# Seven groups of edits around the routing stage of a two-layer decoder trunk, one of them the table of the experts ahead of the token positions

## The chip, the cores and the metric

The kernel runs on one core of a Trainium2 chip. The metric is the device time of one execution in microseconds (us), the median of several runs; smaller is better. The engines named below are PE (TensorE, matmuls and transposes), DVE (VectorE), ACT (ScalarE), POOL (GpSimd) and SP (SyncE, which here only issues DMAs). Each engine runs its own instruction list in order; semaphores tie the lists together.

## What is computed

A trunk of two layers over 256 tokens of width 1024. Layer 0 is windowed attention and a dense SwiGLU; layer 1 is dilated attention and a top-2-of-8 expert SwiGLU. The part of the reference that the change touches most is the end of layer 1:

```python
def moe_swiglu(h, router, w_gate, w_up, w_down):
    logits = jnp.einsum('bsd,de->bse', h, router).astype(jnp.float32)
    vals, idx = lax.top_k(logits, TOP_K)
    gates = jax.nn.softmax(vals, axis=-1)
    combine = jnp.sum(jax.nn.one_hot(idx, N_EXPERTS, dtype=jnp.float32) * gates[..., None], axis=-2)
    y = jnp.zeros_like(h)
    for e in range(N_EXPERTS):
        y = y + combine[..., e:e + 1].astype(h.dtype) * swiglu(h, w_gate[e], w_up[e], w_down[e])
    return y
```

## The kernel before, in words

**Tiling.** The 256 tokens are two tiles of 128 (t = 0 and 1). Weights come in units of 1 MB (128 partitions by 2048 numbers). Every number is split into a high and a low part, so that a product is three matmuls: high by high, high by low, low by high (`three`, L1511 to L1513). SP loads a unit into one of 6 `raw` slots (`load`, L422); ACT makes the high part `whi` (`cut`, L556, 4 slots); DVE subtracts and makes the low part `wlo` (`cut`, L944, and `cut_moe`, L1339, where a fourth slot `under_hn` is used too); PE uses both. DVE's cut frees the `raw` slot: SP's load of unit n+6 waits for DVE's cut of unit n. ACT's cut of unit n+4 waits until PE is done with unit n.

**Stages in order of time.** Memory keys and layer 0's attention (to about 125 us), its dense SwiGLU (to 360), layer 1's input product and attention (to 452), its output product and the routing (452 to 490), and the experts (490 to 1335).

**Dense SwiGLU.** PE runs seven steps. Before the first output product `clear_y` (L1727) writes zeros into the four output banks with four matmuls from a tile `zero`, so that all steps of the loop may add. The two DVE memsets of `zero` (L1210, L1280) serve this and a semaphore.

**Output product of layer 1.** DVE weighs and adds the heads of both tiles (L1263, L1266, L1267, and the memory heads in L1079), then makes the low parts of the transposed rows (`xT_lo`, L983). PE multiplies tile 0 and tile 1 by the two `do` chunks.

**Routing.** For each tile: DVE adds the product to `h`, ACT takes the root mean square (`route_root`), DVE scales (`norm(4, t)`), PE transposes eight blocks (L1534), ACT copies them out (`route_turned`, L771), and PE makes the logits with 16 matmuls of 8 columns (L1847). PE also issues `keep_warm` matmuls (L1518), whose results nobody reads. From the logits DVE ranks the experts of each token, PE counts tokens by five small products (L1853 to L1857), and DVE makes: `one3`, the order of the experts by load (L1330); `pos`, each token's place (L1332, L1333); the picks, 0/1 matrices (`make_pick`, L1344 to L1347); and the table of the experts' numbers `jobs_i` (`expert_numbers`, L1354 to L1357), whose last instruction signals `table_ready`. SP waits for it (L482) before it loads any unit of an expert other than the first one. PE gathers the token rows with 32 matmuls on the picks (`gather`, L1866); ACT copies them out (`gather_out`, L794).

**Experts.** Eight experts run as four pairs, a large one (up to 128 tokens) and a small one (up to 64). A pair is 84 units: a first pass of 8 units (large up and gate, small up and gate), then six steps of 12 units, then 4 units. In the first pair's step 1 PE turns the picks for the later scatter (`put_turned`, L1875 and L1881) and ACT copies them out (`put_out`, L799 and L800). DVE computes the number of pairs (`rest_of_jobs`, L1374 to L1382) between its cuts of the units 7 and 8 of the first pair, and makes the next pair's picks (`build_pick`) after its cut of unit 19. Units are counted from 0 at the start of the first pair below.

The order on every engine is the order in which the code is written; nothing is moved by a scheduler.

Of the kernel before, what the change touches and what calls it, by code (L numbers as in the profile page):

```python
# [21 lines left out]
F32 = mybir.dt.float32  # L22
# [145 lines left out]
def trunk(nc, x, mem, rel_bias_table, mem_norm, norm_mix, norm_ffn, final_norm, swa_w_in, swa_sinks,  # L168
# [16 lines left out]
    with ctx:  # L185
# [42 lines left out]
        with ExitStack() as glu:  # L228
# [10 lines left out]
            zero = sb("zero", [P, 512], F32R, scope=glu)  # L239
# [45 lines left out]
        zero_set, ffn_added = sem("zero_set"), sem("ffn_added")  # L285
# [258 lines left out]
        def _(act):  # L544
# [232 lines left out]
            route_root(0)  # L777
            route_turned(0)
            route_root(1)
# [64 lines left out]
            def experts(pair, first=False, final=False):  # L844
# [16 lines left out]
                low_sums_of(1, pair_unit(pair, 7))  # L861
                small_silu(pair, 0)

                def step(s, begin=False):
# [8 lines left out]
                    if begin:  # L873
                        put_out(pair)
# [53 lines left out]
        def _(dve):  # L928
# [281 lines left out]
            dve.memset(zero[:, :].bitcast(F32), 0.0).then_inc(zero_set, 1)  # L1210
# [51 lines left out]
            for t in range(TILES):  # L1262
                link(dve.tensor_tensor(oraw[:, t, 0:NH, :], oraw[:, t, 0:NH, :],  # L1263
                                       free(sm[:, 96 + 16 * t:97 + 16 * t], (1, NH), (0, HD)), ALU.mult))
                o = oraw[:, t, :, :].rearrange("p i d -> p (i d)")
                link(dve.tensor_tensor(hn[:, t, 0:256], o[:, 0:256], o[:, 256:512], ALU.add))  # L1266
                dve.tensor_tensor(hn[:, t, 0:256], hn[:, t, 0:256], o[:, 512:NH * HD], ALU.add)  # L1267
                memory_out(1, t, hn[:, t, 256:512])
            for t in range(TILES):
                xT_lo(T_CAT1, t)  # L1270
# [9 lines left out]
            dve.memset(zero[:, :].bitcast(F32), 0.0).then_inc(zero_set, 1)  # L1280
            dve.tensor_copy(lower[:, :], ident[:, HALF:P]).then_inc(lower_set, 1)

            def n_lo(t):
# [47 lines left out]
                                   free(job_rank[:, 0:1], (1, NE), (0, NE)), ALU.is_equal))  # L1331
            link(dve.tensor_tensor(place, twice, free(rt[:, 368:369], (NE, 2), (0, NE), (1, NE)), ALU.mult))  # L1332
# [18 lines left out]

            def expert_numbers():

                link(dve.tensor_tensor(number, one3, free(expert_no[:, 0:1], (0, NE), (1, NE)), ALU.mult))  # L1354
                link(dve.tensor_reduce(rt[:, 528:536], number, AX.X, ALU.add))
                dve.tensor_copy(jobs_i[0:1, 2:2 + NE], rt[0:1, 528:536])
                dve.tensor_copy(jobs_i[0:1, 2 + NE:2 + 2 * NE], rt[0:1, 528:536]).then_inc(table_ready, 1)  # L1357
# [71 lines left out]
            def experts(pair, first=False, final=False):  # L1429
# [14 lines left out]
                if first:  # L1444
                    rest_of_jobs()
# [19 lines left out]
                step(1, not first)  # L1465
                if not final:
# [14 lines left out]
            expert_numbers()  # L1481
# [27 lines left out]
        def _(pe):  # L1509
# [213 lines left out]
            def clear_y(tiles):  # L1723

                for t in range(tiles):
                    for b in range(2):
                        pe.matmul(ps[:, B_Y[t][b], :], zero[:, 0:P], zero[:, :], start=True, stop=False)  # L1727


# [56 lines left out]
            pe.wait_ge(zero_set, 1)  # L1786
            clear_y(TILES)
# [3 lines left out]
            with pe.Fori(0, STEPS // 2) as k:  # L1791
                for odd in (1, 0):
                    s, c, even = 2 * k + (2 - odd), FFN0 + 6 * odd, 2 * k + (2 - 2 * odd)
                    products_in(c - 2, even, TILES, s * TILES)
                    unit_out(c + 2, even, dense, 0)
                    for t in range(TILES):
                        hidden_t(t, s * TILES + t)
                    unit_out(c + 3, even, dense, 1)
            for t in range(TILES):
# [201 lines left out]
            def experts(pair, first=False, final=False):  # L2001
# [17 lines left out]
                if not first:  # L2019
# [3 lines left out]
                def step(s, begin=False):  # L2023
# [6 lines left out]
                    if begin:  # L2030
                        if not first:
                            pe.wait_ge(h_added, 4 * pair)
# [39 lines left out]
            pe.wait_ge(zero_set, 2)  # L2072
            pe.wait_ge(lower_set, 1)
            keep_warm(6, 2)
# [34 lines left out]
```

## Time and profile before

| what | us |
|---|---|
| median of 3 runs | 1347.92 |
| lowest and highest run | 1347.65, 1350.37 |
| the profiled execution's own time | 1348.39 |
| its span, from the first to the last instruction | 1346.6 |
| span up to the start of the routing stage | 452 |
| routing stage and output product of layer 1 | 452 to 490 |
| four pairs of experts | 490 to 1335 |

PE is called busy for 98% of the span, DVE for 83%, ACT for 72%. In the experts' stage the 16 DMA engines are busy all the time and move 422 GB/s in most of it. Matmul ends are modelled, so the busy share of PE doesn't tell how far it is from its peak.

### The profile page before, as it was taken

What the parts mean: (1) busy time and instruction counts of PE and PEld (TensorE: products, weight loads), DVE (VectorE), ACT (ScalarE), POOL (GpSimd) and SP (SyncE); (2) the same over time, 40 slices, a digit from 0 to 9 for tenths busy, and PEclk for the clock granted to TensorE, in tenths of its full rate; (3) what the DMA queues carried; (4) which work ended last, traced back from release to release, by engine and by line L of the source; (5) the groups of instructions that cost most, each with busy time, mean ns of one, the idle gap of its engine ahead of it and who ended that gap; (6) DMA issues with size and microseconds to landing.
All of it is one profiled execution on the core that took longest, in us unless ns stands there. A gap on an engine that the chain in (4) does not pass through costs nothing.

```text
span 1346.6 us, 18370 instructions
## 1 busy us (share of the span) xinstructions
PE 1323.5 (98%) x6289; PEld 1047.8 (78%) x6289; DVE 1114.9 (83%) x948; ACT 973.1 (72%) x904; POOL 13.7 (1%) x26
## 2 busy tenths in 40 slices
PE   9999999999999999999999999999999999999997
PEld 7888888888787787777777777777777778777775
DVE  6575544444655779999999999999999999999998
ACT  6555444444454478888898888888888888888886
POOL 1100000000000000000000000000000000000000
PEclk9999999999999989999999999999999999999999
DMA  9823555555361059999999999999999999999994
GB/s 373 315 82 141 210 189 189 189 187 189 125 221 62 18 230 392 421 422 422 421 422 384 423 422 422 421 422 388 410 422 422 421 422 414 388 421 422 422 421 183
DMA packets 61403, 433.28 MB, mean 322 GB/s; under 512 B 7066, under 2 KB 7241, under 8 KB 10032
## 3 DMA queue, kind: packets, MB, share of 16 engines
q1 hardware_dynamic: 59312, 426.80, 78.4%
q0 software_dynamic: 1888, 5.78, 1.4%
q8 instruction: 26, 0.43, 0.1%
q10 hardware_dynamic: 160, 0.14, 0.0%
q14 instruction: 17, 0.14, 0.0%
HBM read 431.60 MB, written 1.09 MB: 321 GB/s over the span
## 4 chain that ended last, share of the span: by engine, by line
PE 65%; DMA 14%; DVE 10%; ACT 6%; issue 5%; ACTq 0%; DVEq 0%; SPq 0%
PE ps L1511 15%; PE ps L1513 15%; PE ps L1512 15%; DMA raw<-in_moe_down 6%; DVE wlo L1339 5%; DMA raw<-in_moe_gate 4%; DMA raw<-in_moe_up 4%; ACT whi L556 3%; PE ps L1938 3%; PE ps L1937 3%; DVE under_hn L1339 3%; PE ps L1952 2%; PE ps L1953 2%; PE ps L1866 1%; PE ps L1635 1%
## 5 line engine op out<-in xcount | busy, mean ns | idle before, releaser
L556 ACT ACTIVATE whi<-raw 128x2048 fp32r<-128x2048 f32 (+1 forms) x403 | 764.7, 1915 | 106.2 <-PE ps L1513 41.6
L1339 DVE TENSOR_TENSOR wlo<-raw,whi 128x2048 fp32r<-128x2048 f32 x249 | 565.2, 2283 | 13.2 <-ACT whi L556 12.5
L1511 PE MATMUL ps<-whi,xx 128*128 128x512 f32 (+1 forms) x880 | 345.2, 392 | 5.3 <-DVE wlo L944 2.4
L1513 PE MATMUL ps<-whi,xx 128*128 128x512 f32 (+1 forms) x880 | 342.1, 389 | 0.0
L1512 PE MATMUL ps<-wlo,xx 128*128 128x512 f32 (+1 forms) x864 | 335.8, 389 | 0.0
L944 DVE TENSOR_TENSOR wlo<-raw,whi 128x2048 fp32r<-128x2048 f32 (+1 forms) x70 | 158.8, 2274 | 88.9 <-PE ps L1513 62.6
L1511 PEld LDWEIGHTS ps<-whi,xx 128*128 128x128 f32 x880 | 165.2, 188 | 46.2 <-DVE wlo L944 3.8
L1339 DVE TENSOR_TENSOR under_hn<-raw,whi 128x2048 fp32r<-128x2048 f32 x84 | 192.0, 2285 | 7.2 <-ACT whi L556 5.8
L1513 PEld LDWEIGHTS ps<-whi,xx 128*128 128x128 f32 x880 | 165.2, 188 | 34.5
L1512 PEld LDWEIGHTS ps<-wlo,xx 128*128 128x128 f32 x864 | 162.2, 188 | 32.4
L1937 PE MATMUL ps<-whi,xx 128*128 128x512 f32 x392 | 155.8, 397 | 0.0
L1511 PE MATMUL ps<-whi,thi 128*128 128x512 f32 x320 | 127.0, 397 | 1.1 <-DVE tlo L1415 0.2
L1513 PE MATMUL ps<-whi,tlo 128*128 128x512 f32 x320 | 125.1, 391 | 0.0
L1512 PE MATMUL ps<-wlo,thi 128*128 128x512 f32 x320 | 124.8, 390 | 0.0
L1937 PEld LDWEIGHTS ps<-whi,xx 128*128 128x128 f32 x392 | 73.7, 188 | 34.4 <-DVE under_hn L1339 0.2
L1938 PE MATMUL ps<-wlo,xx 128*64 128x512 f32 x236 | 93.0, 394 | 0.0
L1953 PE MATMUL ps<-whi,thi 128*128 128x512 f32 x216 | 84.7, 392 | 0.0
L1511 PEld LDWEIGHTS ps<-whi,thi 128*128 128x128 f32 x320 | 60.1, 188 | 17.3 <-DVE wlo L1339 4.9
L1513 PEld LDWEIGHTS ps<-whi,tlo 128*128 128x128 f32 x320 | 60.1, 188 | 13.3
L1512 PEld LDWEIGHTS ps<-wlo,thi 128*128 128x128 f32 x320 | 60.1, 188 | 12.0
L1938 PE MATMUL ps<-under_hn,xx 128*64 128x512 f32 x156 | 61.2, 392 | 0.0
L1953 PEld LDWEIGHTS ps<-whi,thi 128*128 128x128 f32 x216 | 40.6, 188 | 18.3
(259 smaller groups left out, 1184.5 us busy)
## 6 DMA issues: line engine op xcount, KB each, us to landing
raw<-in_moe_up SPq DMA_DIRECT2D x112, 1024.0 KB, 9.4
raw<-in_moe_gate SPq DMA_DIRECT2D x112, 1024.0 KB, 10.0
raw<-in_moe_down SPq DMA_DIRECT2D x112, 1024.0 KB, 9.7
raw<-in_ffn_up SPq DMA_DIRECT2D x14, 1024.0 KB, 4.9
raw<-in_ffn_gate SPq DMA_DIRECT2D x14, 1024.0 KB, 4.8
raw<-in_ffn_down SPq DMA_DIRECT2D x14, 1024.0 KB, 4.8
raw<-in_dil_w_in SPq DMA_DIRECT2D x10, 1024.0 KB, 4.8
raw<-in_swa_w_in SPq DMA_DIRECT2D x4, 1024.0 KB, 19.1
```

The costliest lines, as they stand in the source:

```text
L556: act.activation(whi[:, c % HIS, 0:span(c)], raw[:, c % RAW, 0:span(c)], ACT.Copy).then_inc(hi_ready, 1)
L944: dve.tensor_tensor(wlo[:, c % LOS, 0:n], raw[:, c % RAW, 0:n], whi[:, c % HIS, 0:n].bitcast(F32), ALU.subtract).then_inc(lo_ready, 1)
L1339: dve.tensor_tensor(moe_lo(c), raw[:, c % RAW, :], whi[:, c % HIS, :].bitcast(F32), ALU.subtract)\
L1511: pe.matmul(dst, ahi, bhi, start=start, stop=False)
L1512: pe.matmul(dst, ahi, blo, start=False, stop=False)
L1513: return pe.matmul(dst, alo, bhi, start=False, stop=stop)
L1635: last = pe.matmul(dst, qk[half, pair % 2, qb * P:(qb + 1) * P], qk[half, pair % 2, SEQ:SEQ + nk], start=True, stop=True)
L1866: last = pe.matmul(ps[:, banks[kt], dst], part[:, t, kt * P:(kt + 1) * P], pick[:, t, picks], start=t == 0, stop=t == 1)
L1937: pe.matmul(ps[:, bank, :], both, hi, start=kt == 0, stop=False)
L1938: last = pe.matmul(ps[0:HALF, bank, :], own, lo, start=False, stop=False)
L1952: pe.matmul(ps[0:HALF, B_Y[1][b], :], thi[:, ft, P:P + HALF], moe_lo(c)[:, cols], start=False, stop=False)
L1953: return pe.matmul(ps[:, B_Y[1][b], :], thi[:, ft, P:2 * P], whi[:, c % HIS, cols], start=False, stop=stop)
```

## The change

It is seven groups of small edits:

1. `zero`, its memsets and `clear_y` are gone. The first two steps of the dense loop are written out ahead of the loop, and the first matmul into each output bank starts the sum there.
2. In the output product of layer 1 DVE's `xT_lo` of tile 0 comes ahead of the second addition of tile 1.
3. In the routing ACT does both `route_root` ahead of the first `route_turned`; PE transposes both tiles ahead of the logits, with one run of 12 `keep_warm` matmuls between the two transposes in place of 1, 5 and 1.
4. `expert_numbers` comes right behind `one3`, ahead of `pos` and the picks.
5. PE issues 11 instead of 2 `keep_warm` ahead of the first `gather`.
6. For the first pair, `put_turned` on PE stands ahead of the second `fold` of the first pass, and `put_out` on ACT ahead of `small_silu`, both in place of step 1.
7. `rest_of_jobs` on DVE comes behind step 1 of the first pair.

```diff
-            route_turned(0)
             route_root(1)
+            route_turned(0)
             n_hi(0)
...
                 low_sums_of(1, pair_unit(pair, 7))
+                if first:
+                    put_out(pair)
                 small_silu(pair, 0)
...
-                    if begin:
+                    if begin and not first:
                         put_out(pair)
...
-            dve.memset(zero[:, :].bitcast(F32), 0.0).then_inc(zero_set, 1)
...
+            patterns_added(0)
+            heads_added(0)
+            patterns_added(1)
+            xT_lo(T_CAT1, 0)
+            heads_added(1)
+            xT_lo(T_CAT1, 1)
...
+            expert_numbers()
             link(dve.tensor_tensor(place, twice, free(rt[:, 368:369], (NE, 2), (0, NE), (1, NE)), ALU.mult))
             link(dve.tensor_reduce(pos[:, :, 0:NE], place, AX.X, ALU.add))
...
-                if first:
-                    rest_of_jobs()
                 def step(s, begin=False):
...
                 step(1, not first)
+                if first:
+                    rest_of_jobs()
...
-            expert_numbers()
             cut_upto(MOE0 + 3)
...
-            pe.wait_ge(zero_set, 1)
-            clear_y(TILES)
...
+            dense_steps(0, True)
+            with pe.Fori(1, STEPS // 2) as k:
+                dense_steps(k)
...
-            for t in range(TILES):
-                if t > 0:
-                    keep_warm(B_LG[1], 5)
-                norm_transposed(4, T_ROUTE, t)
-                keep_warm(B_LG[1], 1)
+            norm_transposed(4, T_ROUTE, 0)
+            keep_warm(B_LG[1], 12)
+            norm_transposed(4, T_ROUTE, 1)
+            for t in range(TILES):
                 for kt in range(KT):
...
                 small_in(MOE0 + 7, r, B_GB, 1)
-                if not first:
+                if first:
+                    put_turned(pair)
+                else:
                     scatter(pair - 1, 3)
                 fold(pair, 0, 1)
...
             pe.wait_ge(nlo_ready, 2)
-            pe.wait_ge(zero_set, 2)
             pe.wait_ge(lower_set, 1)
-            keep_warm(6, 2)
+            keep_warm(6, 11)
             gather(0, range(KT), B_X_FIRST)
```

PE in the routing stage, from the end of the output product to the first gather (`mats,hn` are the transposes, `mats` alone the `keep_warm`, `rw,memkv` the logits, `xx,nhi` the first gather). Before:

```order
L1534 MATMUL ps<-mats,hn 128x128 x8
L1518 MATMUL ps<-mats 128x256
L1847 MATMUL ps<-rw,memkv 128x8 x8
L1518 MATMUL ps<-mats 128x256 x5
...
L1857 MATMUL ps<-rt,mats 128x8
L1518 MATMUL ps<-mats 128x256 x2
L1866 MATMUL ps<-xx,nhi 128x192 x2
```

In the changed kernel, the same place:

```order
L1541 MATMUL ps<-mats,hn 128x128 x8
L1525 MATMUL ps<-mats 128x256 x12
L1541 MATMUL ps<-mats,hn 128x128 x8
L1849 MATMUL ps<-rw,memkv 128x8 x16
L1525 MATMUL ps<-mats 128x256 x5
...
L1859 MATMUL ps<-rt,mats 128x8
L1525 MATMUL ps<-mats 128x256 x11
L1868 MATMUL ps<-xx,nhi 128x192 x2
```

The first four rows of the list before occur twice there, once for each tile; now the transposes of tile 1 stand behind 12 dummies, and the logits of both tiles follow each other.

DVE behind `one3` (`pos` are the token positions, `xx<-mats,pos` the picks, `jobs_i` the table). Before:

```order
L1330 TENSOR_TENSOR rt<-rt,mats 128x64
L1332 TENSOR_TENSOR rt<-rt 128x128
L1333 TENSOR_REDUCE pos<-rt 128x2x8
L1344 TENSOR_SCALAR xx<-mats,pos 128x64
...
L1354 TENSOR_TENSOR rt<-rt,mats 128x64
L1355 TENSOR_REDUCE rt<-rt 128x8
L1356 CAST jobs_i<-rt 1x8
```

In the changed kernel:

```order
L1337 TENSOR_TENSOR rt<-rt,mats 128x64
L1341 TENSOR_TENSOR rt<-rt,mats 128x64
L1342 TENSOR_REDUCE rt<-rt 128x8
L1343 CAST jobs_i<-rt 1x8
...
L1347 TENSOR_TENSOR rt<-rt 128x128
L1348 TENSOR_REDUCE pos<-rt 128x2x8
L1359 TENSOR_SCALAR xx<-mats,pos 128x64
```

The four instructions of the table moved from behind the six of the picks to the place right behind `one3`.

## Rows read from the trace of the kernel before

**Rows 1.** stretches: busy PE, PEld, DVE, ACT, POOL; granted clock, DMA share, GB/s

```profile
505.00:530.00 25.00, 23.95 (x114) 17.95 (x113) 24.80 (x23) 21.19 (x20) 0.00 (x0) 1.00 0.99 379
...
560.00:620.00 60.00, 60.00 (x272) 46.63 (x271) 59.68 (x35) 51.84 (x38) 0.00 (x0) 1.00 1.01 422
```

**Rows 2.** timeline 453 to 458 us: start, length, engine, line, operation, idle before

```profile
455.12 0.60 ACT L595 ACTIVATE xx<-ps 128x512 fp32r<-128x512 f32 x1 [5.11 <-PE ps L1534]
...
456.34 0.68 DVE L983 TENSOR_TENSOR xx<-ps,xx 128x512 fp32r<-128x512 f32 x1
...
457.17 0.47 PE L1511 MATMUL ps<-whi,xx 128*128 128x512 f32 x1 [0.85 <-DVE xx L983]
```

**Rows 3.** chain of waits, 448 to 530 us: start, length, what

```profile
468.82 0.87 PE ps L1534 x8
...
470.13 1.77 PE ps L1847 x16
...
471.90 2.26 PE ps L1518 x10
...
483.62 6.78 PE ps L1866 x32
...
521.24 0.79 PE ps L1881 x8
```

**Rows 4.** timeline of DVE around the picks and the table

```profile
481.46 0.22 DVE L1330 TENSOR_TENSOR rt<-rt,mats 128x64 f32<-128x64 f32 x1
...
483.29 0.28 DVE L1347 TENSOR_SCALAR xx<-mats,pos 128x128 fp32r<-128x128 f32 x1
...
483.48 0.21 DVE L1354 TENSOR_TENSOR rt<-rt,mats 128x64 f32<-128x64 f32 x1
...
484.06 0.15 DVE L1357 CAST jobs_i<-rt 1x8 int32<-1x8 f32 x1
```

**Rows 5.** timeline of PE ahead of the first gather

```profile
480.50 1.13 PE L1518 MATMUL ps<-mats 128*128 128x256 f32 x4
```

**Rows 6.** chain of waits, the gather of the second pair

```profile
691.00 0.87 PE ps L1866 x8
```

**Rows 7.** stretches of 1 us, columns as in group 1

```profile
449.00:450.00 1.00, 0.49 (x5) 0.40 (x4) 1.00 (x2) 1.00 (x4) 0.00 (x0) 1.00 0.00 0
...
483.00:484.00 1.00, 0.38 (x2) 0.38 (x2) 0.93 (x7) 0.39 (x2) 0.00 (x0) 0.51 0.00 0
...
489.00:490.00 1.00, 1.00 (x7) 1.00 (x7) 0.86 (x5) 0.81 (x1) 0.00 (x0) 0.57 0.98 401
```

**Rows 8.** timeline of DVE in the first pair

```profile
507.00 0.17 DVE L1374 TENSOR_TENSOR pos<-pos,mats 128x16 f32<-128x16 f32 x1
...
508.52 2.29 DVE L1339 TENSOR_TENSOR wlo<-raw,whi 128x2048 fp32r<-128x2048 f32 x1
...
514.13 2.28 DVE L1339 TENSOR_TENSOR wlo<-raw,whi 128x2048 fp32r<-128x2048 f32 x1
```

**Rows 9.** timeline of PE and ACT in the first pair

```profile
508.98 0.40 PE L1941 MATMUL ps<-whi,xx 128*128 128x512 f32 x1
...
510.87 0.50 PE L1511 MATMUL ps<-whi,xx 128*128 128x512 f32 x1 [0.37 <-DVE wlo L1339]
...
511.03 5.52 ACT L556 ACTIVATE whi<-raw 128x2048 fp32r<-128x2048 f32 x3
...
523.17 0.59 ACT L799 ACTIVATE put<-ps 128x512 fp32r<-128x512 f32 x1
```

**Rows 10.** loads issued in 510:513, then in 539:549, with us to landing

```profile
raw<-in_moe_gate SPq DMA_DIRECT2D x1, 1024.0 KB, 5.5
...
raw<-in_moe_gate SPq DMA_DIRECT2D x2, 1024.0 KB, 7.6
...
raw<-in_moe_down SPq DMA_DIRECT2D x2, 1024.0 KB, 7.1
```

**Rows 11.** timeline of PE ahead of the dense loop

```profile
150.80 0.66 PE L1711 MATMUL ps<-mats,act_h 128*128 128x128 f32 x4 [0.22 <-DVE act_h L1135]
```

More of the change, by code:

```diff
@@ L238, in trunk @@
             ylo = sb("ylo", [P, D], F32R, scope=glu)
-            zero = sb("zero", [P, 512], F32R, scope=glu)
             put = sb("put", [P, 2, SEQ], F32R, scope=glu)
@@ L284, in trunk @@
             sem("g_done"), sem("silu_ready"), sem("act_ready"), sem("t_done"), sem("thi_ready"), sem("tlo_ready"))
-        zero_set, ffn_added = sem("zero_set"), sem("ffn_added")
+        ffn_added = sem("ffn_added")
         xtf_ready, logit_done, top_in, top_exp, rank_in, rank_done, comb_ready, table_ready = (
@@ L777, in _ @@
             route_root(0)
+            route_root(1)
             route_turned(0)
-            route_root(1)
             n_hi(0)
@@ L1261, in _, with patterns_added @@
             memory_weights()
-            for t in range(TILES):
+            def patterns_added(t):
                 link(dve.tensor_tensor(oraw[:, t, 0:NH, :], oraw[:, t, 0:NH, :],
@@ L1266, in _, with heads_added @@
                 link(dve.tensor_tensor(hn[:, t, 0:256], o[:, 0:256], o[:, 256:512], ALU.add))
+            def heads_added(t):
+                o = oraw[:, t, :, :].rearrange("p i d -> p (i d)")
                 dve.tensor_tensor(hn[:, t, 0:256], hn[:, t, 0:256], o[:, 512:NH * HD], ALU.add)
                 memory_out(1, t, hn[:, t, 256:512])
-            for t in range(TILES):
-                xT_lo(T_CAT1, t)
+            patterns_added(0)
[4 more added lines that the diff above has]
+            xT_lo(T_CAT1, 1)
             cut_upto(MOE0 + 1)
@@ L1277, in _ @@
             norm(4, 1, h)
-            dve.memset(zero[:, :].bitcast(F32), 0.0).then_inc(zero_set, 1)
             dve.tensor_copy(lower[:, :], ident[:, HALF:P]).then_inc(lower_set, 1)
@@ L1331, in _, with expert_numbers @@
                                    free(job_rank[:, 0:1], (1, NE), (0, NE)), ALU.is_equal))
+            def expert_numbers():
+                link(dve.tensor_tensor(number, one3, free(expert_no[:, 0:1], (0, NE), (1, NE)), ALU.mult))
+                link(dve.tensor_reduce(rt[:, 528:536], number, AX.X, ALU.add))
+                dve.tensor_copy(jobs_i[0:1, 2:2 + NE], rt[0:1, 528:536])
+                dve.tensor_copy(jobs_i[0:1, 2 + NE:2 + 2 * NE], rt[0:1, 528:536]).then_inc(table_ready, 1)
+            expert_numbers()
             link(dve.tensor_tensor(place, twice, free(rt[:, 368:369], (NE, 2), (0, NE), (1, NE)), ALU.mult))
@@ L1350, in _ @@
                 make_pick(t, lambda odd: slice(odd, odd + 1))
[L1352 to L1357, printed above, removed]
             def combine_gates():
@@ L1721, in products_in @@
                 unit_in(c + 3, rounds, tiles, B_G, 1, g_done)
[L1723 to L1727, printed above, removed]
             pe.wait_ge(warm_set, 1)
@@ L1790, in _, with dense_steps @@
             dense = [turned(t) for t in range(TILES)]
-            with pe.Fori(0, STEPS // 2) as k:
+            def dense_steps(k, begin=False):
                 for odd in (1, 0):
@@ L1794, in _ @@
                     products_in(c - 2, even, TILES, s * TILES)
-                    unit_out(c + 2, even, dense, 0)
+                    unit_out(c + 2, even, dense, 0, begin=begin and odd == 1)
                     for t in range(TILES):
@@ L2029, in step @@
                         small_in(c + 2 + i, rs, B_UB, i)
-                    if begin:
-                        if not first:
-                            pe.wait_ge(h_added, 4 * pair)
+                    if begin and not first:
+                        pe.wait_ge(h_added, 4 * pair)
                         put_turned(pair)
```

## The prediction

> **What bounds the kernel now.** Read the profile in three steps. First the stretches of the experts' stage: from 560 us on the DMA engines are busy all the time and move 422 GB/s, while DVE has 59.68 of 60 us and PE all of them [rows 1]. One unit of 1.049 MB takes 2.49 us at that rate, and a step of 12 units takes 29.8. So the stream of loads sets the pace, with DVE and PE hardly behind. In the 25 us from 505 on the same stream moves only 379 GB/s [rows 1]: it waits there for slots that DVE has not freed, and loses (422 - 379) / 422 x 25 = 2.5 us. What counts of the first pair is therefore when PE and DVE get going, and how far they starve the stream ahead of 530 us.
>
> Second the chain of waits through the routing. It runs on PE nearly without a break: transposes, dummies (the warming matmuls), logits [rows 3]. Then it goes over DVE's ranking and picks to the gather, which stands with 6.78 us for 32 matmuls [rows 3], 0.212 each. In the second pair eight of the same take 0.87, 0.109 each [rows 6]. The reason is the clock: at 483 us it stands at 0.51 of full speed, the 1.2 GHz level, and it is back in the us from 489 [rows 7]. Before it fell PE had done five small products and two dummies, until 481.6 [rows 5], and then stood idle for the picks, whose last instruction ends at 483.57 [rows 4].
>
> Third the timelines of DVE, ACT and PE at the three places where the edits stand. All sums below are made against the profiled execution: span 1346.6 us, its own time 1348.39, that is 0.47 over the median of the runs.
>
> **The dense layer: nothing.** The clearing matmuls end when PE has to wait for DVE anyway: the second tile's transposes start at 150.80, released by DVE's product [rows 11]. Without the clearing PE waits some 0.9 us longer and starts at the same time. The memsets stand where DVE waits for others. The written-out steps issue the same matmuls.
>
> **The output product: -0.6.** DVE's low part of tile 0 started at 456.34, behind both additions of tile 1; its input was there when ACT ended at 455.12 + 0.60 = 455.72, and PE waited 0.85 us for it [rows 2]. Moved ahead of the last two additions it starts at 455.75: 0.59 earlier. The two additions are due only when PE turns tile 1, 3 us later. PE's product follows without a break, so the transposes of the routing, at 468.82 [rows 3], start 0.59 earlier too.
>
> **The dummies of the routing: +2.3.** Five dummies take 2.26 us, so one takes 0.452; a single one fills 470.13 - 468.82 - 0.87 = 0.44 [rows 3]. Before, PE's path up to the last logit was 2 x (0.87 + 0.44 + 1.77) + 2.26 = 8.42 us. Now it is 0.87 + 12 x 0.452 + 0.87 + 2 x 1.77 = 10.70. The earlier root mean square of tile 1 brings nothing, because the twelve dummies end at 468.23 + 0.87 + 5.42 = 474.52, behind the 474.16 at which these transposes started before (471.90 + 2.26). The logits end 2.28 - 0.59 = 1.69 later, and all that DVE and PE make of them moves by that.
>
> **The table ahead: -0.1 for the table, +0.7 for the picks.** The four instructions of the table take from 483.48 to 484.06 + 0.15, about 0.7 us; pos and the picks took from 481.46 + 0.22 = 481.68 to 483.57, 1.8 us with the gap behind them [rows 4]. So the table comes 1.8 earlier behind the logits, and with the logits 1.69 later at 484.1 instead of 484.2. The gain is spent: the loads that wait for it on SP start as before. The picks come 1.69 + 0.7 later, at 485.96. Behind them on DVE stand the cuts of the units 1 and 2, which free slots 2.4 later for the loads of the units 7 and 8; PE needs neither for 10 us, and the stream has a queue then.
>
> **Eleven dummies ahead of the gather: -3.3, and they decide its start.** They begin 1.69 behind 480.50 [rows 5], at 482.19, take 11 x 0.452 = 4.97 and end at 487.16. The picks at 485.96 lie 1.2 inside, so the 0.7 above costs nothing; with a shorter run of dummies it would be paid. The gather starts 3.54 later than 483.62. At full clock it takes 32 x 0.109 = 3.48 in place of 6.78 [rows 3, 6], that is 3.30 less. PE begins the first pair 3.54 - 3.30 = 0.24 later. The two big terms of this change cancel.
>
> **The first pair: -0.5 for ten cuts, then +1.0.** The job arithmetic takes 508.52 - 507.00 = 1.52 us of DVE [rows 8], ahead of the cut of unit 8 for which PE waits at 510.87 [rows 9]. Moved away, that cut comes 1.5 sooner. What is late next is ACT. PE now turns the picks at the end of unit 7 (508.98 + 0.23, a matmul's pitch) for 0.44 + 0.79 = 1.23 us, half of the eight transposes' 0.87 and the gates' products [rows 3], until 510.44. ACT has to wait for that, copies the put matrix and the gates (two copies, 0.65 us by their pitch, the first is the row of 523.17 [rows 9]), and only then does silu and the cut of unit 10. That cut started at 511.03 and now starts near 511.7; it ends one third of 5.52 later, at 513.5 [rows 9]. DVE could have begun its part at 514.13 - 1.52 = 512.6 [rows 8] and stands for 0.9 to 1.0 us. So the cuts of the units 10 to 19 come 0.5 sooner against the start of the pair, and from unit 20 on, behind the moved 1.52, they come 1.0 later. With the start's 0.24: 0.26 sooner, then 1.26 later.
>
> What does that do to the stream? The loads released by these cuts, issued at 540 to 549 us, took 7.6 and 7.1 us to land, while the shortest one in the starved stretch took 5.5 [rows 10]. Issued 1.26 later they have 5.8 left, still above 5.5, so at best none of it is lost and the sooner cuts give 0.3; at worst the stream loses all of the 1.26. The nearest row is the 5.5, so I take the lateness as hidden, and what remains is the start's 0.24.
>
> **Sum.** -0.59 + 2.28 + (the dummies' 4.97 less the 3.12 that PE spent there on two dummies and the wait, 1.85) - 3.30 = +0.24, and 0 behind it. Ends: -0.3 and +1.3. From about 600 us on the stream sets the pace as before and carries the shift to the end. Span 1346.8, the execution's own time 1348.6, and 0.47 below that the median: **1348.1 us**.
>
> **Rivals.**
>
> *The clock falls among the logits (slower).* Before, no run of logits was longer than 1.77 us without dummies on both sides. Now the transposes of tile 1 and 32 matmuls of 8 columns follow each other: 0.87 + 3.54 = 4.41 us with hardly a column moving. If the granted clock falls there as it did at 483 us, PE runs at the 1.2 GHz level for as long as it did then, 483.0 to 489.8 [rows 7], and loses half of 6.8, 3.4 us; everything from the logits to the gather is on PE's path, so the loss reaches the end: 1348.1 + 3.4 = 1351.5. If the five dummies behind the logits bring the clock back halfway, it is 1.7, 1349.8. It decides from the point at which the chip takes 8-column matmuls for idleness. For it: two dummies and five small products ahead of the idle time did not hold the clock. Against it: layer 1's attention, transposes and 64-column matmuls with PE idle for half of the us at 449, at 1.00 [rows 7]. The Trainium skill, "TensorE: Matmul & The Clock Gate", Part 4: PE-mode transpose, says that transposes do not count as PE busy for the clock gate; by that rule the quiet stretch here is all of the 4.41 us and the time would be the 1351.5. The attention row leans against the rule without settling it, since other matmuls stand between the transposes there.
>
> *The stream starves no more (faster).* If the cuts of the units 8 and 9, which come 1.5 sooner, keep the queue full, up to the whole 2.5 us of 505 to 530 come back: 1348.1 - 2.5 = 1345.6. Against it: the waits of DVE on ACT behind it, worked out above.
>
> *The dummies do not hold the clock for the gather.* Then it takes 6.78 again and PE starts 3.3 later: 1351.4. Against it: trains of five dummies ran at full speed, 0.452 each [rows 3].
>
> *The gap in the dense layer.* Without the clearing PE idles about a us at 150; if the clock falls for the same 6.8 us in a stage that PE bounds: +3.4, 1351.5. Against it: the wait of 0.85 at 457 left the matmul behind it at 0.47 us [rows 2], as at full speed.
>
> **How the numbers follow.** Forecast 0.55, clock among the logits 0.27, stream 0.10, gather 0.04, dense gap 0.04. A measurement of this kernel can tell about 0.2%, 2.7 us, from no change. Beyond that on the fast side lies half of the stream's case, 0.05; on the slow side the longer half of the first rival, 0.13, and the last two, together about 0.20; the rest, 0.75, lies within. The range reaches from the stream's 1345.6 to 1351.2, which holds the shorter half of the first rival and leaves out most of its longer half.
>
> **What would show it.** Right: the gather at 3.5 us and granted clock 1.00 from 470 to 500; table_ready within 0.2 us of 484.1; the first expert product within 0.5 of 490.6; a DVE wait for ACT of about 1 us near unit 10. Wrong: the dummies shorter than 0.45, logits at half clock, or the loads of the units 26 to 29 landing more than a us from where they did.

## The result and the profile after

The changed kernel took 1349.92 us (median of 20 runs, 1348.76 to 1355.95) beside 1349.06 us for the kernel before (20 runs, 1346.60 to 1351.46). The ratio is 1.0018, interval 1.0011 to 1.0025: slower by about 2.4 us. It lies near the ratio of the two means, 1351.05 and 1348.86 us; the medians are only 0.86 us apart. The forecast was no change: 1348.1 us, for a kernel before that had 1347.92 in its three runs then.

The median hides what happened. The runs of the changed kernel fall into two groups by TensorE's mean granted clock. Ten of the 20 ran at 0.998 or 0.999 and have a median of 1349.43 us; the other ten ran at 0.994 to 0.997, median 1353.18, though two of these, both at 0.997, took only 1348.83 and 1349.45. (0.998 to 0.999 is what a fall at the very end leaves: in a kernel below whose clock holds through the routing, e1_spread, the last stretch, 1340 to 1350 us, has 0.67 with PE at 0.00. The mean is a coarse sign: the profiled runs of e4_old_order and e9_dummies_between below have 0.998 with the clock low for 3.4 us on the way, so counts of runs below 0.998 are least counts of falls.) The profiled run is the worst of the second group: 1355.95 us, span 1354.1, clock 0.995.

Stretches of the changed kernel, columns as in [rows 1]; the first five answer to [rows 7], the last two to [rows 1]:

```profile
478.00:479.00 1.00, 1.00 (x9) 0.95 (x9) 0.33 (x2) 0.99 (x3) 0.00 (x0) 1.00 0.00 0
479.00:480.00 1.00, 1.00 (x5) 0.88 (x4) 0.92 (x4) 1.00 (x2) 0.00 (x0) 0.78 0.00 0
480.00:481.00 1.00, 1.00 (x4) 0.74 (x3) 0.94 (x5) 1.00 (x2) 0.00 (x0) 0.50 0.00 0
...
489.00:490.00 1.00, 1.00 (x4) 0.82 (x3) 1.00 (x2) 0.00 (x0) 0.00 (x0) 0.60 1.00 426
490.00:491.00 1.00, 1.00 (x7) 0.87 (x6) 1.00 (x1) 0.00 (x0) 0.00 (x0) 1.00 0.99 410
505.00:530.00 25.00, 25.00 (x120) 19.14 (x119) 22.30 (x15) 22.17 (x20) 0.00 (x0) 1.00 0.95 344
560.00:620.00 60.00, 60.00 (x269) 46.06 (x268) 59.06 (x34) 51.52 (x36) 0.00 (x0) 1.00 1.01 422
```

The clock falls to the 1.2 GHz level at 479.6 us and is back at 489.8, so it is low for 10.2 us; before it was low from 483.0 to 489.8. Here it falls a microsecond behind the last logit, while PE is at work on dummies. PE's timeline through the routing (start, length, engine, line, operation; dummies and logits on f32 show as two instructions each, so x24 are twelve dummies, and the 32 logits of the prediction are 16 matmuls) answers to [rows 3, 5]:

```profile
468.04 1.03 PE L1541 MATMUL ps<-mats,hn 128*128 128x128 f32 x8
468.91 5.35 PE L1525 MATMUL ps<-mats 128*128 128x256 f32 x24
474.09 1.04 PE L1541 MATMUL ps<-mats,hn 128*128 128x128 f32 x8
474.96 3.64 PE L1849 MATMUL ps<-rw,memkv 128*128 128x8 f32 x32
478.45 3.54 PE L1525 MATMUL ps<-mats 128*128 128x256 f32 x10
...
483.78 7.97 PE L1525 MATMUL ps<-mats 128*128 128x256 f32 x22
491.40 0.55 PE L1868 MATMUL ps<-xx,nhi 128*128 128x192 f32 x2
...
495.13 0.41 PE L1518 MATMUL ps<-whi,xx 128*128 128x512 f32 x1
```

The five dummies behind the logits take 3.34 us up to the ranking's products, where five took 2.26 before [rows 3]. The eleven ahead of the gather fill 483.78 to 491.40, 7.62 us. The gather does run at full clock, 3.73 us to the first expert product, but that comes at 495.13 instead of 490.23 before:

```profile
490.23 0.41 PE L1511 MATMUL ps<-whi,xx 128*128 128x512 f32 x1
```

On DVE, the end of the table and of the picks [rows 4], and the place near unit 10 [rows 8]:

```profile
485.67 0.15 DVE L1344 CAST jobs_i<-rt 1x8 int32<-1x8 f32 x1
...
487.29 0.28 DVE L1362 TENSOR_SCALAR xx<-mats,pos 128x128 fp32r<-128x128 f32 x1
...
516.92 0.68 DVE L1429 TENSOR_TENSOR act_h<-ps,silu 128x512 f32<-128x512 f32 x1
518.54 2.29 DVE L1354 TENSOR_TENSOR wlo<-raw,whi 128x2048 fp32r<-128x2048 f32 x1 [0.94 <-ACT whi L555]
```

DVE's 0.94 us of idleness ahead of the cut of unit 10 is there. ACT's timeline of the same place answers to [rows 9]: the put matrix is turned late, and silu and the cuts queue behind it.

```profile
515.55 0.60 ACT L798 ACTIVATE put<-ps 128x512 fp32r<-128x512 f32 x1 [0.63 <-PE ps L1883]
516.05 0.16 ACT L799 ACTIVATE gate<-ps 128x2 f32<-128x2 f32 x1
516.10 0.61 ACT L826 ACTIVATE silu<-ps 128x512 f32<-128x512 f32 x1
```

How the 7.5 us of the profiled span arose can be followed cut by cut. The table gives, for DVE's n-th cut of the experts' stage (`cut_moe`; the 0th at 493.08 us before, unit 3; the 332nd at 1330.64), its start less the start of the same cut before, from the timelines of the profiled runs:

```
cut no.              0      6     10     18     40     60    180    324
start before, us  493.1  511.3  520.8  541.0  593.1  642.3  949.9 1309.3
changed           +4.90  +3.39  +4.41  +5.93  +6.63  +7.15  +8.45  +7.56
e1_spread         +0.09  -1.44  -0.39  +1.14  +1.13  +0.62  +1.37  +0.74
e3_jobs_between   +1.39  +1.40  +1.39  +1.40  +1.40  +1.90  +2.37  +2.94
e12_both_mended   +1.00  +1.00  +1.00  +1.00  +0.99  +1.04  +1.21  +0.82
e6_no_table       -3.22  -3.22  -3.23  -3.22  -3.20  -2.67  -2.98  -2.84
e10_jobs_late     -3.48  -5.02  -4.63  -3.07  -3.07  -2.98  -1.87  -1.19
```

Of the 7.5 us, 4.9 are there at the first cut: the clock. The first pair takes 1.5 off and adds 2.5. The rest comes while the stream of loads takes over, about 590 us, and the differences of the six kernels wander by 0.4 to 1.9 us later on.

### The profile page after: what moved, and what is told of

It reads as the page before. It is cut to its first block, busy times and chain, and to the rows that moved or that the text cites. A ratio compares the mean times of both kernels' runs of the same rounds, so it can differ in the third digit from the quotient of the medians.

```text
span 1354.1 us, 18399 instructions
## 1 busy us (share of the span) xinstructions
PE 1331.7 (98%) x6313; PEld 1053.0 (78%) x6313; DVE 1114.5 (82%) x946; ACT 974.2 (72%) x904; POOL 13.7 (1%) x26
## 4 chain that ended last, share of the span: by engine, by line
PE 60%; DMA 14%; DVE 12%; issue 7%; ACT 6%; ACTq 0%; DVEq 0%; SPq 0%
PE ps L1518 14%; PE ps L1520 14%; PE ps L1519 14%; DMA raw<-in_moe_down 6%; DVE wlo L1354 6%; DMA raw<-in_moe_up 5%; DMA raw<-in_moe_gate 4%; ACT whi L555 3%; DVE under_hn L1354 3%; PE ps L1940 3%; PE ps L1939 3%; PE ps L1954 2%; PE ps L1955 2%; PE ps L1525 1%; PE ps L1642 1%
```

## The experiments

Theory 1 was that the clock falls because of the row of logits; theory 2, that the wait behind it does it, as before. Edits are against the changed kernel unless said otherwise.

**e1_spread: the same dummies, set apart.**

```diff
-            keep_warm(B_LG[1], 12)
+            keep_warm(B_LG[1], 7)
             norm_transposed(4, T_ROUTE, 1)
             for t in range(TILES):
+                if t > 0:
+                    keep_warm(B_LG[1], 5)
                 for kt in range(KT):
```

> The changed kernel with its twelve routing dummies split: seven ahead of the transposes of tile 1 and five between the logits of tile 0 and those of tile 1. The number of PE instructions and the length of the path (10.70 us) stay. Theory 1 (the clock falls because the transposes of tile 1 and 32 matmuls of 8 columns follow each other): the clock stays at 1.00 from 470 to 490 us in nearly all executions, the group of executions above 1353 us is gone, median 1349.3, highest below 1351.5, gather 3.5 us behind eleven dummies of 5.0. Theory 2 (what brings the fall is what comes after the logits, that is the wait for the ranking with five small products, as in the kernel before): nothing changes, about a third of the executions lies above 1353 and the median near 1349.9.

1349.75 us, ratio 1.0008 (0.9999 to 1.0017). All 11 runs at 0.998 or 0.999, none over 1351.40. PE's timeline in e1_spread:

```profile
467.85 1.03 PE L1541 MATMUL ps<-mats,hn 128*128 128x128 f32 x8
...
472.86 1.85 PE L1851 MATMUL ps<-rw,memkv 128*128 128x8 f32 x16
474.57 2.40 PE L1525 MATMUL ps<-mats 128*128 128x256 f32 x10
476.81 1.85 PE L1851 MATMUL ps<-rw,memkv 128*128 128x8 f32 x16
478.51 2.40 PE L1525 MATMUL ps<-mats 128*128 128x256 f32 x10
...
481.92 5.01 PE L1525 MATMUL ps<-mats 128*128 128x256 f32 x22
486.59 0.55 PE L1870 MATMUL ps<-xx,nhi 128*128 128x192 f32 x2
...
490.32 0.41 PE L1518 MATMUL ps<-whi,xx 128*128 128x512 f32 x1
```

and its stretches where the changed kernel ran at half clock:

```profile
479.00:480.00 1.00, 1.00 (x6) 0.87 (x6) 0.93 (x4) 0.77 (x1) 0.00 (x0) 1.00 0.00 0
480.00:481.00 1.00, 1.00 (x8) 0.76 (x6) 0.93 (x6) 0.22 (x2) 0.00 (x0) 1.00 0.00 0
```

Only the spacing differs, and the fall is gone. Theory 2 is out: the ranking's products and the wait stand where they stood.

**e9_dummies_between: the row cut at its front.** Seven dummies, the transposes of tile 1, five dummies, 32 logits.

```diff
-            keep_warm(B_LG[1], 12)
+            keep_warm(B_LG[1], 7)
             norm_transposed(4, T_ROUTE, 1)
+            keep_warm(B_LG[1], 5)
```

> The changed kernel with five of its twelve routing dummies between the transposes of tile 1 and the logits: transposes of tile 0, seven dummies, transposes of tile 1, five dummies, then all 32 logits without a break. The same PE instructions, the same 10.70 us. It asks what makes the quiet stretch. Theory 1a (transposes are as quiet as the logits: the 0.87 + 3.54 = 4.41 us in a row are too long): the row is cut to 3.54 us, the clock holds in nearly all executions, none above 1352, median near 1349.7 as with the dummies between the logits. Theory 1b (the 3.54 us of logits alone suffice): the clock falls in a third or more of the executions, mean granted clock 0.997 and less, highest above 1352.5.

1351.49 us, 1.0024 (1.0015 to 1.0033); eight of 11 runs at 0.997 or less, highest 1355.16: theory 1b. In its profiled run the stretches

```profile
479.00:480.00 1.00, 1.00 (x5) 0.80 (x4) 0.93 (x4) 0.82 (x1) 0.00 (x0) 0.55 0.00 0
480.00:481.00 1.00, 1.00 (x4) 0.82 (x3) 0.93 (x6) 0.18 (x1) 0.00 (x0) 0.50 0.00 0
...
482.00:483.00 1.00, 1.00 (x8) 0.89 (x6) 0.00 (x0) 0.54 (x2) 0.00 (x0) 0.74 0.00 0
483.00:484.00 1.00, 1.00 (x8) 0.97 (x9) 0.40 (x3) 0.00 (x0) 0.00 (x0) 1.00 0.00 0
```

show the clock low from 479.1 to 482.5, 3.4 us only, behind this row on PE:

```profile
472.91 2.32 PE L1525 MATMUL ps<-mats 128*128 128x256 f32 x10
475.07 3.63 PE L1850 MATMUL ps<-rw,memkv 128*128 128x8 f32 x32
```

So the 32 logits in a row are enough, and for how long the clock stays low differs from run to run.

**e2_warm2: two dummies ahead of the gather.** `keep_warm(6, 11)` becomes `keep_warm(6, 2)`.

> The changed kernel with two dummies ahead of the gather in place of eleven. Theory 1 and the prediction's sum: where the clock holds to the end of the logits, PE stands idle for the picks until about 486.0 and the gather runs at the 1.2 GHz level, 6.8 us in place of 3.5, so the first expert product comes near 492.8 instead of 490.6 and the time is about 2 us over the faster group of the changed kernel, 1351.4 (or 1350 if the stream of loads takes up the lateness). Where the clock falls at 479.6 already, the dummies that the changed kernel runs at half clock are saved: the first product near 493.2 instead of 495.1, so the slower group is some 2 us faster, near 1352. The spread between the executions shrinks from 7 us to some 3.

1354.05 us, 1.0039 (1.0027 to 1.0052), the slowest of all; six runs, 0.993 to 0.997. PE's timeline:

```profile
483.82 2.05 PE L1525 MATMUL ps<-mats 128*128 128x256 f32 x4
487.67 0.74 PE L1868 MATMUL ps<-xx,nhi 128*128 128x192 f32 x2 [1.79 <-DVE xx L1362]
...
493.94 0.42 PE L1518 MATMUL ps<-whi,xx 128*128 128x512 f32 x1
```

The first product is where it was expected for a fall at 479.6 (493.2; measured 493.94), but every run has a low clock, not some. That fits a second fall at the wait for the picks, as in the kernel before [rows 7], where the row of logits has not brought one already; the one trace shows a single long fall. The time is a miss: some 1351.4 to 1352 with a spread of 3 us was expected, and the runs have 1354.05 and 5.3.

**e11_order_alone: the kernel before with the third group alone.**

```diff
             route_root(0)
-            route_turned(0)
             route_root(1)
+            route_turned(0)
...
+            norm_transposed(4, T_ROUTE, 0)
+            keep_warm(B_LG[1], 12)
+            norm_transposed(4, T_ROUTE, 1)
             for t in range(TILES):
-                if t > 0:
-                    keep_warm(B_LG[1], 5)
-                norm_transposed(4, T_ROUTE, t)
-                keep_warm(B_LG[1], 1)
```

> The kernel before with the third group alone: on ACT the root of tile 1 ahead of the copies of tile 0, on PE transposes, twelve dummies, transposes, 32 logits. Theory 1: the path to the last logit is 2.3 us longer in every execution, and in a part of them the clock falls near 480 already, before the ranking's products, and stays low until behind the gather, as in the kernel with two dummies: median between 1350.5 and 1353.5, the highest above 1353. If the order costs only its path: 1350.7, with the spread of the kernel before (about 3.5 us).

1352.80 us, 1.0031 (1.0019 to 1.0043); five of six runs at 0.995 or less. Its profiled run shows both falls one behind the other, at 479.9 and at 486.7:

```profile
479.00:480.00 1.00, 1.00 (x7) 0.95 (x7) 0.52 (x3) 1.00 (x2) 0.00 (x0) 0.93 0.00 0
480.00:481.00 1.00, 1.00 (x4) 0.74 (x4) 0.90 (x5) 1.00 (x2) 0.00 (x0) 0.50 0.00 0
...
484.00:485.00 1.00, 1.00 (x8) 0.88 (x7) 0.64 (x4) 0.29 (x2) 0.00 (x0) 1.00 0.00 0
486.00:487.00 1.00, 0.00 (x0) 0.00 (x0) 0.96 (x6) 0.00 (x0) 0.00 (x0) 0.84 0.00 0
487.00:488.00 1.00, 0.57 (x3) 0.58 (x3) 0.93 (x7) 0.00 (x0) 0.00 (x0) 0.50 0.00 0
```

**e4_old_order: PE's order as before, ACT's as changed.** The PE part of the diff above, undone.

> The changed kernel with PE's order in the routing as before (each tile's transposes, one dummy, its logits, five dummies between the tiles), all else as changed. By the prediction's sum the logits end 2.28 us earlier (476.6), the table is ready near 481.9, the eleven dummies end near 484.9, and the first expert product comes 2.28 us earlier, near 488.4: 1347.1 if the clock holds. Theory 1: the clock holds in nearly all executions, none above 1351. Theory 2: the clock falls in part of the executions as in the changed kernel, and the two groups stay, each 2.3 us earlier.

A miss: 1351.77 us, 1.0030 (1.0018 to 1.0041), not 1347.1. PE's timeline:

```profile
471.96 1.95 PE L1850 MATMUL ps<-rw,memkv 128*128 128x8 f32 x16 [1.58 <-ACT memkv L770]
473.77 3.48 PE L1525 MATMUL ps<-mats 128*128 128x256 f32 x10
477.04 1.69 PE L1541 MATMUL ps<-mats,hn 128*128 128x128 f32 x8
```

On ACT the root of tile 1 stands ahead of the copies of tile 0's transposes, and it waits for DVE. PE, which now wants those copies at once, stands for 1.58 us, and the clock falls at 475.0, for 3.4 us here; five of seven runs are at 0.997 or less. So dummies between the logits of the two tiles do not hold the clock by themselves: here a stand and one tile's logits follow each other, 1.58 + 1.81 us, about as long together as the row of logits in e9 (3.49). That this is what brings the fall was not tested apart. The two halves of the third group belong together: the twelve dummies hide what ACT's order costs.

**e3_jobs_between: the job arithmetic back in its place.**

```diff
                         add_scattered(pair - 1, (i - 6,))
+                if first:
+                    rest_of_jobs()
                 def step(s, begin=False):
...
                 step(1, not first)
-                if first:
-                    rest_of_jobs()
```

> The changed kernel with the job arithmetic (rest_of_jobs, 1.52 us of DVE) back between the cuts of the units 7 and 8, all else as changed. The prediction's step: the wait of DVE for ACT near unit 10 (0.94 us in the trace of the changed kernel) goes, and from unit 20 on the cuts come 0.9 us earlier against the start of the pair. If the stream hides the lateness, as the prediction took it, the time does not move (within 0.3 us of the changed kernel at the same clock). If the stream passes it on, the time falls by 0.9 us. The granted clock is not touched, so the two groups of executions stay.

1350.98 us, 1.0021 (1.0012 to 1.0030); five of 11 runs below 0.998. The clock covers up what was to be measured. The trace does not: in the table the cuts of e3_jobs_between are late by the same 1.39 to 1.40 us from the first to the 40th, where e1_spread goes from +0.09 to -1.44 and on to +1.14.

**e12_both_mended: e1_spread's and e3_jobs_between's edits together.**

> The changed kernel with both repairs: five of its routing dummies between the logits of the two tiles, and the job arithmetic back between the cuts of the units 7 and 8. If the loss of the changed kernel is the clock and the lateness of the cuts from unit 20 on, nothing is left: the first expert product near 490.3, the cuts of the first pair within 0.2 us of the kernel before throughout, ratio 1.0000 within 0.0008. If something else costs time as well, it shows here as a ratio over 1.0008.

The profiled run agrees in the first pair (flat to 0.01 us; of its +1.00, 0.63 are there already at the dense layer's second transposes, 151.43 instead of 150.80). The time does not: 1350.10 us, 1.0012 (1.0003 to 1.0021), where at most 1.0008 was expected. So it was asked whether a third group costs something:

**e13_mended_again** (the same kernel), **e14_mended_put** (with group 6 undone), **e15_mended_clear** (with group 1 undone), **e16_mended_table** (with group 4 undone), together on one chip. The edits are those parts of the change's diff, reversed.

> The changed kernel with both repairs once more, beside three kernels that differ from it by one group each. If the 1.0012 was the spread of the executions: 1.0000 to 1.0006 here, since by the sum only the 0.24 us of PE's later start is left. If it is a third cost: 1.0012 again, and one of the other three kernels lies 1.6 us below this one.

> The repaired kernel with the put matrix turned and copied where it was before (group 6 undone). The two traces with the job arithmetic in its old place had the same lag against the kernel before at every cut from the first to the 40th, so group 6 should cost nothing: within 0.3 us of the repaired kernel. If it is the third cost, 1.6 us faster.

> The repaired kernel with the clearing matmuls and the loop of the dense layer as before (group 1 undone). The traces have the transposes of tile 1 at 150.74 against 150.80 us, so it should cost nothing: within 0.3 us of the repaired kernel. If group 1 is the third cost (in the executions of which there is no trace), 1.6 us faster.

> The repaired kernel with the table behind the picks, as before (group 4 undone). The eleven dummies decide the gather's start, so PE starts as in the repaired kernel; the loads start 1.8 us later. With the three edits alone the table ahead was worth nothing (0.9987 with it, 0.9984 without): within 0.4 us of the repaired kernel. If the early loads are the third cost, 1.6 us faster; if they are worth what their start says, 1.8 us slower.

1.0005 (0.9996 to 1.0014), 1.0009 (1.0000 to 1.0018), 1.0011 (1.0002 to 1.0020) and 1.0001 (0.9992 to 1.0010). No kernel lies 1.6 us below e13, the lowest 0.5; e14 and e15 came out above it by 0.5 and 0.8 us, where at most 0.3 either way was expected. All intervals overlap, and they are too wide to exclude a cost of a us in any one group. In all of these kernels, e1_spread among them, PE needs 339.77 to 339.80 us from the dense layer's transposes (150.80 before) to the first expert product, against 339.43 before: +0.35 on PE's path. The six ratios average 1.0008, 1.0 us. The 0.65 us between these two figures is within the error of each ratio, and stays open.

**e7_table_alone and e8_dummies_alone: the kernel before with one edit each,** group 4, and `keep_warm(6, 2)` made `keep_warm(6, 11)`. Theory 3 is that the time at which PE starts the first pair is passed to the end in full; theory 4, that the stream of loads sets the end, so that only an earlier start of the loads counts.

> The kernel before with the table ahead of the positions and picks as its only edit. Table near 482.4 instead of 484.2, the first load of the experts with it; picks 0.7 us later, and the gather with them, at half clock as before, so the first expert product near 491.1 instead of 490.4. Theory 3: 0.7 us slower than before. Theory 4: 1.8 us faster.

> The kernel before with eleven dummies instead of two ahead of the gather as its only edit. They start at 480.5 and end near 485.5, 1.9 us behind the picks; the gather takes 3.5 us at full clock, first expert product near 489.0, 1.4 us ahead of the kernel before. Theory 3: 1.4 us faster than before. Theory 4: no change, since the table comes at 484.2 as before. All executions at 0.998 and up, so a narrower spread than the kernel before if the fall of the clock makes its spread.

The table alone: 1.0004 (0.9995 to 1.0013). The first load was issued at 483.69 instead of 485.21 and the first product came at 491.00, as expected, 0.77 later (0.47 of it behind the dense layer's transposes); the time fits theory 3 and excludes the 1.8 us gain of theory 4. The dummies alone: 0.9995 (0.9986 to 1.0004). PE's path to the first product became 1.40 us shorter (338.03 us from the dense layer's transposes), and all 11 runs are at 0.998 or 0.999; of the 1.4 us only 0.7 show in the ratio, which does not exclude 1.4.

**e5_few_edits and e6_no_table: the kernel before with the edits that pay.** e6: group 2 (the low part of tile 0 first) and `keep_warm(6, 8)`; e5: these and group 4.

> The kernel before with three of the edits alone: the low part of tile 0 ahead of the additions of tile 1, the table ahead of the positions and picks, and eight dummies (not two, not eleven) ahead of the gather. The order of transposes and logits and the whole first pair stay as before. By the prediction's terms: everything from 456 us on 0.59 us earlier; table near 481.8; picks near 483.7, the eight dummies end near 483.5, so the gather starts near 483.7 and takes 3.5 us at full clock: first expert product near 487.2, 3.2 us ahead of the kernel before. Theory 3 (the start of the first pair on PE is passed to the end in full): 3.2 us faster than before, 0.9976. Theory 4 (the stream of loads sets the end, and only the table's 1.8 + 0.6 us count): at most 2.4 us faster; if only a part of it, 1 us. The clock holds in all executions (0.998 and up), since no train of logits is longer than before and the dummies cover the wait for the picks.

> As the kernel with three of the edits, but the table stays behind the picks, as before; so two edits, the low part and the eight dummies. Picks near 483.0, dummies to 483.5, gather from 483.5 to 487.0, table near 483.6, 1.8 us later than with the table ahead. Theory 3 (PE's start counts, the loads have slack): the same time as with the table ahead, or 0.2 us faster. Theory 4 (the loads' start counts): about 1.8 us slower than with the table ahead.

e5: 1346.24 us, 0.9987 (0.9978 to 0.9996). e6: **1345.56 us, 0.9984 (0.9975 to 0.9993)**, faster than both kernels. PE's timeline in e6_no_table:

```profile
479.91 3.72 PE L1526 MATMUL ps<-mats 128*128 128x256 f32 x16
483.28 0.55 PE L1874 MATMUL ps<-xx,nhi 128*128 128x192 f32 x2
...
487.02 0.41 PE L1519 MATMUL ps<-whi,xx 128*128 128x512 f32 x1
```

The picks are ready at 482.98, the eight dummies end 0.3 us later, the gather takes 3.74 us, and PE is 3.2 us ahead, of which 2.8 are left at the end of the trace; the ratio gives 2.2 (0.9 to 3.4). The stream no longer starves in 505 to 530 us, where it moved 379 GB/s before [rows 1]:

```profile
505.00:530.00 25.00, 23.95 (x111) 18.11 (x111) 24.97 (x18) 21.16 (x19) 0.00 (x0) 1.00 1.01 421
```

In e5_few_edits, whose first load was issued 1.65 us earlier (482.98 instead of 484.63), the same stretch still has

```profile
505.00:530.00 25.00, 23.98 (x111) 18.06 (x111) 24.89 (x20) 21.16 (x19) 0.00 (x0) 1.00 1.00 390
```

and yet by 560 us both kernels have moved the same: 30.98 and 31.01 MB on the loads' queue since 480 us, 29.86 in the kernel before. What the stream lost in this stretch of e5 it had gained ahead of it, so a low rate there is not by itself lost time.

The table ahead adds nothing to the time: in e5 the picks come later and the gather starts at 483.79. In all three pairs that differ by it (e5 and e6, e7 and before, e13 and e16) the kernel with the table ahead has the higher ratio, by 0.0003 to 0.0004, which is within the error of each.

**e10_jobs_late: e6 with the job arithmetic behind the first step, put matrix as before.**

> The kernel with two edits (low part of tile 0 first, eight dummies ahead of the gather), with the job arithmetic moved behind the first step as in the changed kernel, but with the put matrix where it was before. The prediction's step says that the cut of unit 10 waits 0.94 us because ACT copies the put matrix ahead of silu. Without that copy there the wait should shrink to about 0.3 us, so against the kernel with two edits the cuts of the units 8 and 9 come 1.5 us sooner, 10 to 19 some 1.2 sooner, and from unit 20 on 0.3 later instead of 1.05. Time within 0.3 us of the kernel with two edits. Rival: the wait stays near 0.9 us whatever ACT copies, so from unit 20 on 0.9 later and 0.4 us or more slower.

0.9986 (0.9978 to 0.9995), beside e6's 0.9984. DVE's timeline at unit 10:

```profile
509.49 2.29 DVE L1347 TENSOR_TENSOR wlo<-raw,whi 128x2048 fp32r<-128x2048 f32 x1 [0.29 <-ACT whi L556]
```

0.29 us of waiting, with 0.3 expected, where the changed kernel has 0.94: the other 0.65 fits the put matrix on ACT, though the two kernels also differ in groups ahead of the first pair.

## Why the prediction was wrong, step by step

**Dense layer: right.** In the changed kernel PE waits longer and starts at the same time, 150.74 instead of 150.80 [rows 11]:

```profile
150.74 0.66 PE L1718 MATMUL ps<-mats,act_h 128*128 128x128 f32 x4 [1.13 <-DVE act_h L1136]
```

**Output product: right.** The low part starts at 455.74 (455.75 was predicted) and the routing's transposes come 0.56 us earlier against the dense layer's (317.30 instead of 317.86 us behind them).

**Dummies of the routing, table, picks, eleven dummies, gather: right where the clock holds.** In e1_spread the path from the first transposes to the last logit is 478.51 - 467.85 = 10.66 us (10.70; the changed kernel itself has 478.45 - 468.04 = 10.41), to the end of the picks 17.79 (17.73), to the first expert product 22.47 (22.41). Two terms were off and cancel: the eleven dummies take 4.67 us, not 4.97, and the gather to the first product 3.73, not 3.48. A dummy in the train of eleven takes 0.425 us there, below the 0.45 that the prediction named as a sign of being wrong. The ten runs of the changed kernel at 0.998 and 0.999 lie 0.37 us over the kernel before, for a sum of 0.24.

**First pair: right.** In e1_spread, against its start, the cuts of the units 10 to 19 come 0.47 us sooner and those from unit 20 on 1.05 later, for 0.5 and 1.0 predicted; DVE's wait is 0.94 and 0.96 us for 0.9 to 1.0.

**The stream: half right.** In e1_spread the loads issued at 540 to 551 us took 6.0 and 5.7 us to land, for 5.8 predicted. But +1.14 at cut 18 is still +0.62 at cut 60: of the 1.05 about half is passed on in that trace. The times cannot tell: with the lateness repaired (e12 to e16) the ratios lie from 1.0001 to 1.0012 and average 1.0008, which is e1_spread's.

**The clock: here the prediction failed, in the choice and in the price.** The step that failed is that the sum prices everything from the last logit to the gather at full clock ("11 x 0.452 = 4.97" for the eleven dummies above all) and puts the fall of the clock at nothing. The first rival had the cause, the logits in a row, and got a chance of 0.27 as if it were true or untrue of the kernel. It is decided anew in each run. In the three kernels that have the logits in a row and eleven dummies (the changed one, e3, e9), 23 of 42 runs show a mean clock below 0.998; with dummies between the logits none of 66 do (e1, e12 to e16, all at 1.00 from 440 to 504 us in their profiled runs), nor any of 44 in the order of before with eight or eleven dummies (e5, e6, e8, e10). The exception is e4, five of seven, where PE stands ahead of the logits. The argument that outweighed the rival was the row at 449 us, where PE was half idle at full clock [rows 7]; that is other work, and it was the nearest row, not a near one.

The price was half of 6.8 us, 3.4. Measured, the two groups of runs lie 1353.18 - 1349.43 = 3.75 us apart, and the profiled run is 495.13 - 468.04 = 27.09 us from the transposes to the first product, against 22.47 in e1_spread: 4.62 us, of which the eleven dummies carry 7.62 - 4.67 = 2.95. So the rival's price was too low because of the term "they decide its start": dummies that end 1.2 us behind the picks at full clock sit on the path themselves, and when the clock falls ahead of them they take 1.6 times as long. In the kernel before the fall comes behind only two dummies, with PE idle [rows 5, 7]. At half of the runs the 3.75 us make 1.9 of the 2.4 us that were measured; the remaining 0.5 does not differ from the sum's 0.24 by more than the interval allows.

The Trainium skill, "TensorE: Matmul & The Clock Gate", Part 4: PE-mode transpose, says that the full clock does not engage for transposes, since they do not count as PE busy in the same way. Its outcome for this kernel, a fall, came true in half of the runs, but e9, which takes the transposes out of the row, has no fewer falls (8 of 11 against 10 of 20), so the runs do not bear out that the transposes had a part in it. Part 1 of the same page (The HAM clock gate) says that how many matmuls of one kernel run at the low level at its start differs from run to run; the runs here show the like for a fall in the middle of a kernel, of which that passage does not speak: ten of 20 below 0.998 and ten not.

**The stream starves no more: not here.** It moved 344 GB/s from 505 to 530 us in the disturbed run. In e1, where the clock holds and the cuts of the units 8 and 9 come sooner as the rival wants, it moved 383, beside 379 before:

```profile
505.00:530.00 25.00, 25.00 (x120) 19.13 (x119) 24.04 (x14) 22.39 (x20) 0.00 (x0) 1.00 0.99 383
```

So in that trace these cuts do not fill the queue. It filled in e6, which leaves them where they were and has PE 3.2 us ahead; that is another mechanism than the rival's.

## What to carry to other kernels

Dummies that are to hold the clock belong between the quiet pieces, not behind them: the same twelve, moved from one spot to two, made the difference between half of the runs below 0.998, the two halves 3.75 us apart, and none. Size a train of dummies to end when the data it waits for arrive (eight here, by the trace of e6; no two kernels differ by eight against eleven alone), since whatever runs longer is on the path, and longer still at half clock (7.62 instead of 4.67 us for the eleven). And where a chance event per run is a rival, its weight belongs into the forecast as a mixture: half the runs at +3.75 us made most of a ratio of 1.0018, although the median of the better half stayed within 0.4 us of the kernel before.

## What the runs showed of the hardware that was not expected

The time for which the clock stays low differs between profiled runs that all have the row of logits: 3.4 us (e3, e9), 10.2 (changed), 13.6 (e2, 479.6 to 493.2), each at 0.50; before, behind the wait for the picks, it was 6.8. It can fall while PE is busy: at 479.6 in the changed kernel PE has run dummies without a break for a microsecond. And the start of the dense layer's second transposes differs by a microsecond between profiled runs of kernels that are alike up to there or nearly so (150.48 to 151.62). It goes through to the first expert product of each, and may be part of the spread between the runs of one kernel (2.6 us in e7, 4.9 in the kernel before); its cause is open.
